# Head passes of two mixers interleaved slot by slot in a two-layer bidirectional backbone on eight cores

## The diff under test

The item numbers stay. An HGRN item of head h and block step i is now projected in slot 10h + 2i and a retention item in slot 10h + 2i + 9, so that even slots project HGRN and odd ones retention. The second scan comes 10 slots after the projection (in slots 49 to 53 for the last retention head). A layer has 56 slots instead of 48. Heads of even number pass over the blocks upward (prompt first) in the first scan, heads of odd number downward. Each engine has one step order for even and one for odd slots, beside those for the start of layer 0 and for the end of a layer. With it come these:

- both output gates of a pair of slots are projected in the even slot, into two tiles;
- ScalarE takes Silu for the HGRN query and all output gates, and the two VectorE multiplications that followed a Sigmoid are gone;
- the HGRN scores of both directions go into one bank (64 columns for each pair of chunks and direction) and are masked by one VectorE instruction instead of two; their product with the values is 16 matmuls of 64 rows and 64 columns, in two halves with a wait between them, instead of 8 of 128 and 128;
- scan states, initial states and the ends of decays have buffers of their own for each kind or parity of head; values and rope tables have one buffer instead of two.

```diff
-ORDER1 = ((4, 3, 2, 1, 0), (0, 1, 2, 3, 4))
-ORDER2 = ((0, 1, 2, 3, 4), (4, 3, 2, 1, 0))
+PASSES = ((0, 1, 2, 3, 4), (4, 3, 2, 1, 0))
+def blocks1(j):
+    return PASSES[j // 5 // 2 % 2]
+def proj_slot(j):
+    kind, h, i = item(j)
+    return 10 * h + 2 * i + 9 * kind
+def second_slot(j):
+    kind, h, i = item(j)
+    return 49 + i if (kind, h) == (1, 3) else proj_slot(j) + 10
...
-        self.proj, self.gate, self.first, self.second, self.out = (self.at(t - k) for k in (0, 1, 2, 6, 7))
+        self.proj, self.gate, self.first, self.copy = (PROJ_AT.get(t - k) for k in (0, 1, 2, 3))
+        self.second, self.out, self.end = (SECOND_AT.get(t - k) for k in (0, 1, 2))
+        self.gates = (self.out, self.second) if t % 2 == 0 else (None, None)
...
                 for d in range(2):
                     late = 32 if d == 0 else 0
                     for c in range(4):
                         t0 = b * TB + c * 128
-                        pe.matmul(sc[d][:, c, :].rearrange("p (g t) -> p g t", t=64)[:, :, late:late + 32],
-                                  lhsT=Km[d][:, t0:t0 + 128],
-                                  rhs=Qm[d][:, t0:t0 + 128].rearrange("p (g t) -> p g t", t=64)[:, :, late:late + 32],
-                                  start=True, stop=True)
+                        for g in range(2):
+                            e0 = 64 * g
+                            pe.matmul(sc[e0:e0 + 64, d, c, late:late + 32], lhsT=Km[d][:, t0 + e0:t0 + e0 + 64],
+                                      rhs=Qm[d][:, t0 + e0 + late:t0 + e0 + late + 32], start=True, stop=True,
+                                      tile_position=(0, e0))
...
-                for c in range(4 if part == 1 else 0):
-                    for d in range(2 if kind == 0 else 1):
-                        pe.matmul(pO[:, c * 128:(c + 1) * 128], lhsT=v[:, c, :], rhs=Am[d][:, c, :],
-                                  start=(c == 0 and d == 0), stop=False)
+                for c in range(4):
+                    if kind == 0:
+                        p0 = 64 * (part - 1)
+                        if part == 2 and c == 0:
+                            pw.wait_ge(s["oh"], C("oh", (l, j)))
+                        for d in range(2):
+                            m = pe.matmul(pO[:, c * 128 + p0:c * 128 + p0 + 64], lhsT=v[p0:p0 + 64, c, :],
+                                          rhs=AmH[p0:p0 + 64, d, c, :], start=(part == 1 and c == 0 and d == 0), stop=False)
...
-                ac.activation(out=QSB[j % 2], in_=pq[:, :], func=AF.Sigmoid).then_inc(s["pj_act"], 1)
+                ac.activation(out=QSB[hgrn_number(j) % 2], in_=pq[:, :], func=AF.Silu).then_inc(s["pj_act"], 1)
...
-                ac.activation(out=sgg[:, :], in_=pg[:, :],
-                              func=AF.Sigmoid if Slot(t).hgrn_proj is not None else AF.Silu).then_inc(s["pj_act"], 1)
+                ac.activation(out=sgg_of(j), in_=pg[:, :], func=AF.Silu).then_inc(s["pj_act"], 1)
```

TensorE's orders for the slots in the middle of a layer, three of the old five and the two new ones:

```diff
-                elif 1 < t % 10 < 5:
-                    gate_b; query; output_gate; transposes 3; outputs 1; outputs 2; gate_f; state_sums 3;
-                    scores; transposes 2; head_squares; values; state_sums 2; ada_tiles
-                elif t % 10 == 5:
-                    transposes 3; values; transposes 2; ret_key; state_sums 3; output_gate; ada_tiles; outputs 1;
-                    outputs 2; state_sums 2; scores; ret_query; rotate k; head_squares; rotate q
-                else:
-                    output_gate; transposes 3; values; state_sums 3; transposes 2; ret_key; scores; outputs 1;
-                    outputs 2; ada_tiles; ret_query; state_sums 2; rotate k; head_squares; rotate q
+                elif t % 2 == 0:
+                    gate_f; transposes 3; output_gate 0; query; state_sums 3; output_gate 1; transposes 2; outputs 1;
+                    outputs 2; gate_b; scores; head_squares; state_sums 2; ada_tiles; values
+                else:
+                    transposes 3; ada_tiles; ret_key; values; transposes 2; state_sums 3; scores; outputs 1;
+                    outputs 2; ret_query; rotate k; state_sums 2; head_squares; rotate q
```

More of the change, by code:

```diff
@@ L41 @@
 C_HF = 264
-C_HB = 392
-C_Q = 520
-NCST = 522
+C_Q = 392
+NCST = 394
 A_DP = 0
@@ L177, in roped @@
 def roped(l, j):
-    return j if j is not None and ORDER1[l][j % 5] > 0 else None
+    return j if j is not None and blocks1(j)[j % 5] > 0 else None
 def plain(l, j):
-    return j if j is not None and (item(j)[0] == 0 or ORDER1[l][j % 5] == 0) else None
+    return j if j is not None and (item(j)[0] == 0 or blocks1(j)[j % 5] == 0) else None
 def score_groups(l, j):
@@ L190, in score_groups @@
         return one("a", l, j)
-    return one("s0", l, j) + one("s1", l, j)
+    return one("s", l, j)
 def tensor_groups(l, t):
@@ L198, in tensor_groups @@
     if l == 0 and t == 0:
+        g += one("zf", l, w.hgrn_proj)
         g += one("t3", l, w.second)
-        g += one("zf", l, w.hgrn_proj)
-        g += one("t2", l, w.first)
-        g += one("ss", l, w.sum)
+        g += [("ada",) + x for x in ada_of(l, t)]
         g += one("zb", l, w.hgrn_proj)
[L204 to L234, removed]
         g += score_groups(l, w.second)
@@ L238, in tensor_groups @@
         g += one("ss", l, w.sum)
-    elif t % 10 == 1:
+        g += one("t2", l, w.first)
+        g += one("g", l, w.gates[1])
+        g += one("g", l, w.gates[0])
+    elif l == 0 and t < 8 and t % 2 == 0:
+        g += one("zf", l, w.hgrn_proj)
+        g += score_groups(l, w.second)
         g += one("t3", l, w.second)
+        g += one("q", l, w.hgrn_proj)
+        g += one("t2", l, w.first)
+        g += one("g", l, w.gates[1])
         g += one("zb", l, w.hgrn_proj)
[L242 to L245, removed]
+        g += one("v", l, w.value)
@@ L246, in tensor_groups @@
         g += one("ss", l, w.sum)
+        g += one("g", l, w.gates[0])
+        g += [("ada",) + x for x in ada_of(l, t)]
+    elif l == 0 and t < 8:
+        g += one("t3", l, w.second)
+        g += one("q", l, w.ret_proj)
         g += score_groups(l, w.second)
         g += one("v", l, w.value)
+        g += one("k", l, w.ret_proj)
+        g += one("t2", l, w.first)
         g += [("ada",) + x for x in ada_of(l, t)]
-    elif 1 < t % 10 < 5:
-        g += one("zb", l, w.hgrn_proj)
-        g += one("q", l, w.hgrn_proj)
-        g += one("g", l, w.out)
+        g += one("ss", l, w.sum)
+        g += one("rq", l, roped(l, w.ret_proj))
+        g += one("rk", l, roped(l, w.ret_proj))
+    elif t >= 49:
@@ L254, in tensor_groups @@
         g += one("t3", l, w.second)
-        g += one("zf", l, w.hgrn_proj)
+        g += one("g", l, w.gates[0])
         g += score_groups(l, w.second)
         g += one("t2", l, w.first)
+        g += one("g", l, w.gates[1])
+        g += [("ada",) + x for x in ada_of(l, t)]
         g += one("ss", l, w.sum)
         g += one("v", l, w.value)
+    elif t % 2 == 0:
+        g += one("zf", l, w.hgrn_proj)
+        g += one("t3", l, w.second)
+        g += one("g", l, w.gates[0])
+        g += one("q", l, w.hgrn_proj)
+        g += one("g", l, w.gates[1])
+        g += one("t2", l, w.first)
+        g += one("zb", l, w.hgrn_proj)
+        g += score_groups(l, w.second)
+        g += one("ss", l, w.sum)
@@ L304, in scalar_groups @@
     if l == 0 and t == 0:
-        g += one("g", l, w.out)
-        g += one("t2", l, w.first)
+        g += one("v", l, plain(l, w.value))
+        g += one("ss", l, w.sum)
+        g += one("t3", l, w.second)
         g += one("zf", l, w.hgrn_proj)
@@ L310, in scalar_groups @@
         g += one("ss", l, w.sum)
         g += one("t3", l, w.second)
+        g += one("q", l, w.ret_proj)
+        g += one("k", l, w.ret_proj)
+        g += one("t2", l, w.first)
         g += one("v", l, plain(l, w.value))
-    elif l == 0 and t < 4:
+    elif t >= 49:
         g += one("t3", l, w.second)
         g += one("t2", l, w.first)
[L316 to L343, removed]
@@ L386, in vector_groups @@
     if l == 0 and t == 0:
+        g += [("ada",) + x for x in ada_of(l, t)]
         g += one("v", l, w.ret_value)
-        g += one("g", l, w.out)
-        g += one("q", l, w.hgrn_proj)
+        g += score_groups(l, w.second)
+    elif l == 0 and t < 8 and t % 2 == 0:
+        g += one("v", l, w.ret_value)
         g += score_groups(l, w.second)
         g += [("ada",) + x for x in ada_of(l, t)]
-    elif l == 0 and t < 4:
-        g += one("q", l, w.hgrn_proj)
+    elif l == 0 and t < 8:
+        g += score_groups(l, w.second)
+        g += one("k", l, roped(l, w.ret_proj))
+        g += one("q", l, roped(l, w.ret_proj))
+        g += [("ada",) + x for x in ada_of(l, t)]
+        g += one("rq", l, roped(l, w.ret_proj))
+        g += one("rk", l, roped(l, w.ret_proj))
+    elif t >= 49:
+        g += score_groups(l, w.second)
+        g += one("v", l, w.ret_value)
+        g += [("ada",) + x for x in ada_of(l, t)]
+    elif t % 2 == 0:
         g += score_groups(l, w.second)
```

(130 more changed lines are left out.)

1397 lines of the change are left out of this document (432 added, 965 removed).

## The program it belongs to

```python
def chunk_scan(q, k, v, logf, s0):            # S_t = diag(f_t) S_{t-1} + k_t v_t^T,  o_t = S_t^T q_t
    ...
def bidirectional_scan(q, k_f, k_b, v, g_f, g_b, s0):
    o_f, S_f = chunk_scan(q, k_f, v, g_f, s0[:, 0])
    o_b, S_b = chunk_scan(flip(q), flip(k_b), flip(v), flip(g_b), s0[:, 1])
    return o_f + flip(o_b), jnp.stack([S_f, S_b], axis=1)
def token_mixers(h, p, s0_h, s0_r, pos):
    qa, zf, zb, ia, ga, qb, kb, vb, gb = jnp.split(h @ p["w_in"], IN_OFFSETS, axis=-1)
    lg_f, k_f = hgrn_gate(zf, p["lb"][0]); lg_b, k_b = hgrn_gate(zb, p["lb"][1])
    o_a, S_a = bidirectional_scan(heads(silu(qa)), k_f, k_b, heads(ia), lg_f, lg_b, s0_h)
    o_a = head_norm(o_a, p["hgrn_norm"], center=False) * silu(ga)
    qh, kh = rope_2d(heads(qb)), rope_2d(heads(kb) * DK_B ** -0.5)      # rope for the sample only
    o_b, S_b = bidirectional_scan(qh, kh, kh, heads(vb), gam_f, gam_b, s0_r)
    o_b = head_norm(o_b, p["ret_norm"], center=True) * silu(gb)
    return concat([o_a, o_b]) @ p["w_out"], S_a, S_b
def layer(x, cond, s0_h, s0_r, pos, p):
    x = x + g_m * token_mixers(rmsnorm(x) * (1 + sc_m) + sh_m, ...)
    x = x + g_f * ((silu(gate) * up) @ p["w_down"])
```

## Baseline

| | |
|---|---|
| time, median of 3 runs | 2601.92 us (2599.15 to 2610.01) |
| the profiled execution | 2606.87 us, span 2605.8 us on its slowest core |
| cores | 2579.0 to 2605.8 us |
| TensorE matmul busy | 2257.4 us, 87% of the span, 15852 matmuls |
| VectorE busy | 1396.5 us, 54%, 2728 instructions |
| ScalarE busy | 1285.2 us, 49%, 2112 instructions |
| GpSimd busy | 833.8 us, 32%, 938 instructions |
| chain that ended last | TensorE 65%, VectorE 9%, ScalarE 8%, issue 8%, DMA 7%, GpSimd 2% |

### Profiler output for the unedited kernel

The page is one execution under the profiler, slowest core; times in us unless marked ns, Lnnn a source line. Parts: engine busy times, 40 slices in busy tenths (PEclk is TensorE's granted clock), DMA queues, the critical chain, the costliest instruction groups (busy, mean ns, idle before and its releaser), DMA issues.

```text
span 2605.8 us, 48553 instructions; the slowest of 8 cores (2579.0 to 2605.8 us)
## 1 busy us (share of the span) xinstructions
PE 2257.4 (87%) x15852; PEld 1174.5 (45%) x15852; DVE 1396.5 (54%) x2728; ACT 1285.2 (49%) x2112; POOL 833.8 (32%) x938
## 2 busy tenths in 40 slices
PE   2469788978599999999996979788869999999997
PEld 1235455545244444444444545545534444444443
DVE  3567888788414343434227888787852434243422
ACT  4657767687424333333327686767763323232321
POOL 0257868686210000000006687867631000000000
PEclk9689999999799999999999999999989999999999
DMA  8666564854565566665636747476136565655463
GB/s 246 128 98 113 102 117 84 142 94 83 150 194 177 178 204 189 196 190 155 184 100 122 121 83 125 83 134 105 45 126 212 176 188 192 198 190 179 153 186 121
DMA packets 139222, 381.81 MB, mean 147 GB/s; under 512 B 12576, under 2 KB 34592, under 8 KB 136544
## 3 DMA queue, kind: packets, MB, share of 16 engines
q1 hardware_dynamic: 111040, 299.25, 37.3%
q0 software_dynamic: 27936, 79.44, 20.4%
HBM read 421.64 MB, written 74.45 MB: 190 GB/s over the span
## 4 chain that ended last, share of the span: by engine, by line
PE 65%; DVE 9%; ACT 8%; issue 8%; DMA 7%; POOL 2%; SPq 0%; DVEq 0%; ACTq 0%; POOLq 0%
PE pj L1005 58%; DVE u_s L2116 3%; PE pj L1047 2%; DMA rr_s<-xT 2%; DMA o_cat<-och_s 2%; DMA rh_s<-ada_w 2%; ACT hT_s L1502 1%; DVE och_s L2197 1%; PE pO L1161 1%; ACT rh_s L1661 1%; POOL sgg_s L2823 1%; DMA tn_s<-ada_w 1%; PE pO L1150 1%; DVE rh_s L2183 1%; DVE am_s L2524 1%
## 5 line engine op out<-in xcount | busy, mean ns | idle before, releaser
L1005 PE MATMUL pj<-hT_s,rh_s 128*128 128x512 bf16 x3520 | 769.7, 381 | 16.3 <-ACT hT_s L1502 9.8
L1005 PEld LDWEIGHTS pj<-hT_s,rh_s 128*128 128x128 bf16 x3520 | 345.2, 98 | 435.9 <-issue 25.9
L2621 DVE TENSOR_TENSOR rh_s<-pj,u_s 128x512 bf16<-128x512 f32 x220 | 152.2, 692 | 566.9 <-PE pj L1005 502.1
L1005 PE MATMUL pj<-rh_s 128*128 128x512 bf16 x1760 | 382.8, 379 | 1.9 <-DVE rh_s L2621 1.9
L1960 ACT ACTIVATE u_s<-pj 128x512 f32<-128x512 f32 x220 | 130.8, 594 | 464.1 <-PE pj L1005 463.9
L1005 PEld LDWEIGHTS pj<-rh_s 128*128 128x128 bf16 x1760 | 172.1, 98 | 210.0 <-issue 2.8
L2116 DVE SCALAR_TENSOR_TENSOR u_s<-u_s,g_s,pP 128x128 f32<-128x128 f32 x624 | 214.0, 343 | 57.7 <-PE pP L1088 13.5
L1005 PE MATMUL pj<-hT_s,hw_s 128*128 128x512 bf16 x960 | 227.0, 386 | 12.8 <-ACT hT_s L1502 7.5
L1005 PE MATMUL pj<-hT_s,rr_s 128*128 128x512 bf16 x640 | 159.2, 396 | 5.4 <-ACT rh_s L1543 2.9
L1005 PE MATMUL pj<-hT_s,gw_s 128*128 128x512 bf16 x640 | 157.8, 391 | 5.4 <-DVE rh_s L2214 2.5
L2538 DVE SCALAR_TENSOR_TENSOR rr_s<-pj,small_s,rr_s 128x512 f32<-128x512 f32 x96 | 72.1, 751 | 157.8 <-PE pj L1005 157.8
(11 more groups left out here) (191 smaller groups left out, 3581.5 us busy)
## 6 DMA issues: line engine op xcount, KB each, us to landing
rh_s<-w_up_b SPq DMA_DIRECT2D x220, 512.0 KB, 3.9
rh_s<-w_down_b SPq DMA_DIRECT2D x80, 704.0 KB, 4.3
w_up_b<-w_up POOLq DMA_DIRECT2D x44, 512.0 KB, 6.9
tn_s<-ada_w POOLq DMA_DIRECT2D x80, 256.0 KB, 5.7
rh_s<-w_out_b SPq DMA_DIRECT2D x40, 512.0 KB, 4.3
rr_s<-xT SPq DMA_DIRECT2D x8, 2048.0 KB, 15.0
ro_s<-rope SPq DMA_DIRECT2D x32, 512.0 KB, 6.2
w_down_b<-w_down POOLq DMA_DIRECT2D x16, 704.0 KB, 8.9
```

The source lines that it names most:

```text
L1005: i = pe.matmul(po[:, :], lhsT=w[:, kc, :], rhs=src[:, kc, :], start=(kc == 0), stop=(kc == nk - 1))
L2621: ve.tensor_tensor(out=act[:, j, :], in0=pu[:, :], in1=gate[j % 2], op=ALU.mult).then_inc(s["pj_dve"], 1)
```

## Measured

The edit cost 1.6% of the run time.

The changed kernel took 2646.74 us (median of 4 runs, 2644.86 to 2647.5) against 2602.35 us: slower by a factor of 1.0165, with a 95% interval of 1.0142 to 1.0188. That is 44 us more, where 32 us less was predicted.

The account below looks back on a forecast made before the run. TensorE's work was taken to pace the full slots once both kinds of work were mixed. With -72 us there and +40 us for thin slots, the sum was -32 us: 2570 us predicted, range 2500 to 2650 us.

Parts of the forecast that it names:

- The middle: Full slots, about 30 in each of two layers: TensorE's work paces them, 12.85 us each, 1.2 less, -72 us.
- The 0.93: TensorE's occupancy in a full slot with both kinds of work, between the mean's 0.82 and the dense stretch's 0.975.
- The relief for VectorE: For each HGRN item, two multiplications and one mask are taken from VectorE, 3 x 0.68 = 2.0 us.
- The added matmuls: On TensorE, 8 score and 8 output matmuls more for each HGRN item: 0.7 us an item, 0.35 a slot.
- The thin slots: Eight more slots a layer, start and end thinly filled: 2.5 us lost for each of 16, +40 us.
- its own other side: Thin slots run as chains of waits, 7 us each, +112 us; with half the steady gain 2678 us; slower: 0.28.

## Looking back

### Why the prediction was wrong

The main cause of the measured outcome, 2646.74 us against 2602.35: the reordering doubles the distance between HGRN items at the start of a layer, where nothing else is there to fill the slots, and a slot costs nearly the same there. With each layer's mixer cut at TensorE's own instructions (a start, from its first HGRN projection to the values of the fifth retention item; a middle of 20 slots; an end up to the output projection), the starts of the two layers grew by 41 and 71 us, and the lighter ends gave back 36 and 35. The middles, where the gain should have come from, gave 2 us together. That is 40 of the 44 us.

**The middle: wrong, and this decided it.** The prediction took TensorE's work for what paces a full slot and let it be busy 0.93 of the time once both kinds of work were mixed, for 1.2 us less in each slot. The 0.93 was chosen between the mean and the densest stretch of the old order; no row showed that a mix reaches it. TensorE was busy 0.830 of the middle of layer 1 before and 0.849 after, and that of layer 0 even took 4 us longer. Two stretches with TensorE at 97% and at 70% do not mean that their mix runs at 93%: mixed, the four engines were busy 74 to 85% of the middle (in 107 us of full pairs of slots TensorE had 93.0, VectorE 91.9, GpSimd 88.2, ScalarE 82.0), in fixed orders and with waits on each other in every slot. A delay of 2.8 us on ScalarE in ten full items, in a stretch where it is busy only 74%, cost about 2 us of each, so TensorE's work alone does not set the pace. That the engines hold each other up in a ring is the reading of this; work was not taken off TensorE in the middle.

**The relief for VectorE: came, and was used up.** Three instructions of 0.68 us went for each HGRN item, as the prediction said. In the middle of layer 1 that is some 20 us for ten items, and four copies of initial states that had taken 14.3 us took 1.9, yet VectorE's busy time fell by 2.5 us on core 4, and in the middle of layer 0 it rose by 10. Its groups in the middle of layer 1, before and then after, core 4:

```profile
L2183 DVE TENSOR_TENSOR_SCAN rh_s<-cst_s,rh_s 128x264 f32<-128x264 f32 x20 | 18.5, 924 | 0.3 <-DVE rh_s L2181 0.3
L2181 DVE TENSOR_TENSOR_SCAN rh_s<-cst_s,rh_s 128x264 f32<-128x264 f32 x20 | 17.9, 896 | 1.0 <-DVE u_s L2116 1.0
L2254 DVE TENSOR_TENSOR rh_s<-rh_s 128x512 bf16<-128x512 f32 x20 | 17.7, 918 | 5.4 <-ACT rh_s L1661 5.4
```

```profile
L2001 DVE TENSOR_TENSOR_SCAN rh_s<-cst_s,rh_s 128x264 f32<-128x264 f32 x20 | 27.6, 1380 | 0.0
...
L2052 DVE TENSOR_TENSOR rh_s<-rh_s 128x512 bf16<-128x512 f32 x20 | 21.7, 1125 | 0.0
L2003 DVE TENSOR_TENSOR_SCAN rh_s<-cst_s,rh_s 128x264 f32<-128x264 f32 x20 | 19.9, 997 | 0.0
```

The same scans and multiplications on two SBUF inputs rose from 54.1 to 69.2 us, and in the middle of layer 0 from 54.4 to 70.7. Over the whole trace of the changed kernel the first scan takes 0.69 us where GpSimd computes in less than a tenth of it and 1.41 us in the mean where it does in more; after the change 56 of 80 such scans meet GpSimd's work, before it 43. The Trainium skill, SBUF — State Buffer, section "SBUF: two separate sides", says that VectorE and GpSimd share one pair of ports that is locked for a whole instruction, by VectorE too when it has two SBUF inputs and GpSimd reads SBUF. The durations here agree with that. That the new order lets the two meet more often is read from the trace and was not tried in a run.

**The added matmuls: mis-sized.** The prediction added 0.35 us a slot for more and smaller matmuls, 7 us in 20 slots. TensorE's busy time in the 20 middle slots of layer 1 was 231.7 us before and after, and over the cores with all records its median rose by less than 1 us.

**The thin slots: right in the sum, and partly by luck.** The prediction charged 2.5 us for each of the 16 extra slots, 40 us, and worked that figure out from no row; starts and ends together cost 43. But this is the difference of two terms that it did not have: the starts alone cost 113 us, 7 for each extra slot, which is the price of its own other side (thin slots that run as chains of waits, +112 us), and the ends, with as many slots as before, gave 70 back. Chains of waits is what they are. In a thin pair of slots an item passes from a gate's sigmoid on ScalarE to the next projection on TensorE, back to ScalarE for sigmoid and logarithm, to 7 us of GpSimd and to the transposes, 17.9 us from one item to the next in one of the faster pairs. With half the projection work left out in layer 1's thin slots TensorE was busy 14 us less there, which saved 4.4 us there and nothing measurable in all, while 28 us of added ScalarE work in the thin slots of both layers cost 27. TensorE's granted clock, which is at one of its two levels of 1.2 and 2.4 GHz, fell in the mean from 0.93 to 0.86 over the start of layer 1 as its load became thinner, and to 0.76 over slots 0 to 10, where a projection in the ring took 3.21 us for it instead of 1.89; with half the work gone it was 0.65 there.

**Not foreseen: the ada weights.** In the kernel before TensorE waited 26 to 40 us a core for ada weights in the start of layer 0; the change also moved their first tiles to later slots, and these waits are gone. This gain lies within the 41 us by which that start grew, so the thin slots of layer 0 may cost nearly as much as the 71 us of layer 1. It is read from the waits; no run moved these tiles alone.

**Not foreseen: the mixer's weights.** HGRN now projects until one slot before its next head, so a single buffer leaves one slot for a load, and TensorE waited 26 to 50 us a core for mixer weights, most at the head changes. As a cause this was the strongest rival, and it is small: with the weights of later heads not loaded at all, the changed kernel gained 25 us and the kernel before, which never waited for them, 19 (from two executions), and they stayed 38 us apart. With the loads gone the waits for GpSimd's keys grew. With the bytes kept in the queue but sent to DRAM the kernel even became slower, by 30 us, and TensorE's waits for the ada weights behind them rose from 3 to 7 us a core to 37 to 62; the same edit in the kernel before cost 25 us that its trace does not show.

**The table loads: in the ring, and cheap.** The prediction had no term for them. The changed order makes 233, 15 more than the old one, and in each even slot a Silu between two Sigmoids brings two of 1.28 us. Sigmoid in place of Silu took 75 of them and 94.6 us off ScalarE and some 2 us off each thin pair, but only some 8 us off the time, which may be noise: in layer 1 the wait at the next head's weights grew by 3 us.

What stays open: how much of the middle's lost gain is due to VectorE and GpSimd meeting, how much to the order of the steps. A start of layer 1 with retention from its first slot on, which would test the thin slots most directly, was not tried.

### What to carry to other kernels

When two kinds of work alternate in blocks and the profile shows one engine full in one block and others in the other, compare the mean busy shares before hoping for the mix: with four engines at 74 to 85% and waits among them in every slot, mixing gave 2 us of 555. Count what the interleave does to the filling of the pipeline, at the pace of the ring (here 11 us a slot, with a new item in every slot as in every second), and to the distance between the last use of a single buffer and its next. Taking 94.6 us of table loads off ScalarE gave some 8 us, while adding 28 us to it cost 27 in the thin slots and about 20 in the full ones: that a delay costs time does not mean that its removal gives as much back.

### What the runs showed of the hardware

- A VectorE scan of 128x264 took 0.67 us alone and up to 3.6 us beside GpSimd's elementwise work; before the change the longest first scan took 1.86 us.
- 27 loads of 256 KB sent to DRAM from the GpSimd queue landed after 14.5 us in the median in the changed order and 5.8 us in the order before: in the changed order four of these transfers are issued within 2 us at a head change, in the order before any two lie at least 8 us apart, and the ada weights behind them in the queue came late. That transfers of this queue wait for each other would explain both; it was not tried by itself.
- Each switch of ScalarE's function set took 1283 ns in all 233 cases of the changed kernel, and the next activation began 1.29 us after the start of its load; in 140 of them, on core 5, the load itself began less than 0.1 us after the instruction before it. The Trainium skill, ScalarE: Activation LUTs, section "What ACT_TABLE_LOAD costs", has the same 1283 ns; the drain of about 1380 ns that it adds, for about 2.66 us in total, does not show in these cases.
